# Attention scores of a core's own tokens as fp32r hi and lo products, the two heads of a pair issued in turn into two banks

## The edit

- The scores of units 0 to 7 become three fp32r products per head, of `q_hi`, `q_lo`, `kT_hi` and `kT_lo`. The two heads, which lie in the upper and the lower 64 rows of the array, are issued in turn, one into `work[0]`, the other into the second half of `gate_bank`.
- GpSimd makes `q_hi` and `q_lo` of each unit in its own share of step `att n`, in two buffers; VectorE makes `kT_lo` once.
- TensorE waits for these, and for the rows that VectorE reads from `gate_bank`; a following `gates` step waits until VectorE has read the scores.
- Both heads' scores are issued at the head of the unit; the wait between them is gone. Sample units stay in fp32, but also go into two banks.
- The lo rows of the gates are copied straight into `f_row` and `i_row`, which frees the memory of `f_lo` and `i_lo`.

```diff
+    score_bank = [work[0][:, 0:KEYS], gate_bank[:, KEYS:2 * KEYS]]
...
@@ gpsimd
+            elif step == "att" and n < 2 * GRP:
+                j, queries, _, _, _ = unit(n)
+                if n == 0:
+                    pool.wait_ge(qs_sb, 4)
+                if n >= 2:
+                    pool.wait_ge(S_ps, n - 1)
+                pool.tensor_copy(q_hi[n % 2][:], qa[:, j, queries]).then_inc(q_split, 1)
+                pool.wait_ge(q_split, 2 * n + 1)
+                pool.tensor_tensor(q_lo[n % 2][:], qa[:, j, queries], q_hi[n % 2][:], ALU.subtract).then_inc(q_split, 1)
...
@@ scalar
-                act.activation(f_lo[:, 0:w], gate_bank[LO_ROWS + F_ROWS:LO_ROWS + F_ROWS + HEADS, 0:w], ACT.Copy)
-                act.activation(i_lo[:, 0:w], gate_bank[LO_ROWS:LO_ROWS + HEADS, 0:w], ACT.Copy).then_inc(gates_lo, 1)
+                act.activation(f_row[:, 0:w], gate_bank[LO_ROWS + F_ROWS:LO_ROWS + F_ROWS + HEADS, 0:w], ACT.Copy)
+                act.activation(i_row[:, 0:w], gate_bank[LO_ROWS:LO_ROWS + HEADS, 0:w], ACT.Copy).then_inc(gates_lo, 1)
...
-                act.activation(kT[:], work[0][:, 0:3 * P], ACT.Copy)
+                act.activation(kT_hi[:], work[0][:, 0:3 * P], ACT.Copy).then_inc(kT_split, 1)
...
@@ tensor
-        def scores(u, g):
+        def scores(u):
             j, queries, r, keys, tile = unit(u)
-            k_from = kT_dec[:] if tile == 2 else kT[:, tile * P:tile * P + KEYS]
-            d, S = slice(g * HD, (g + 1) * HD), work[0][:].rearrange("p (g k) -> p g k", g=KVH)
-            return pe.matmul(S[0:r, g, 0:sum(keys)], qa[d, j, queries], k_from[d, :], start=True, stop=True)
+            halves = [(slice(g * HD, (g + 1) * HD), score_bank[g]) for g in range(KVH)]
+            if tile == 2:
+                for d, out in halves:
+                    ins = pe.matmul(out[0:r, 0:sum(keys)], qa[d, j, queries], kT_dec[d, :], start=True, stop=True)
+                return ins
+            k, hi, lo = slice(tile * P, tile * P + KEYS), q_hi[u % 2], q_lo[u % 2]
+            for n, (q, keys_of) in enumerate(((hi, kT_hi), (lo, kT_hi), (hi, kT_lo))):
+                for d, out in halves:
+                    ins = pe.matmul(out[:], q[d, :], keys_of[d, k], start=n == 0, stop=n == 2)
+            return ins
...
                 if s >= 1:
                     pe.wait_ge(row_v, (s - 1) * ROW_V + 2)
+                if in_gate_bank["scores"]:
+                    pe.wait_ge(soft_v, (in_gate_bank["scores"] - 1) * SOFT_V + 2)
...
             elif step == "att":
                 if n < UNITS:
                     pe.wait_ge(kT_sb, 1)
+                    pe.wait_ge(kT_split, 2)
+                    if n < 2 * GRP:
+                        pe.wait_ge(q_split, 2 * n + 2)
                     if n >= 1:
                         pe.wait_ge(soft_v, (n - 1) * SOFT_V + 2)
-                    scores(n, 0).then_inc(S_first, 1)
+                    pe.wait_ge(row_v, in_gate_bank["set"] * ROW_V + 2)
+                    in_gate_bank["scores"] = n + 1
+                    scores(n).then_inc(S_ps, 1)
...
-                if n < UNITS:
-
-                    pe.wait_ge(S_first, n + 1)
-                    scores(n, 1).then_inc(S_ps, 1)
...
@@ vector
+            elif step == "kT" and n == 0:
+                dve.wait_ge(kT_split, 1)
+                dve.tensor_tensor(kT_lo[:], work[0][:, 0:3 * P], kT_hi[:], ALU.subtract).then_inc(kT_split, 1)
```

More of the change, by code:

```diff
@@ L294, in program @@
     w_gate, wg_raw = area("w_gate", [P, KC, P], F32R), area("wg_raw", [P, KC, P // 2])
-    f_lo, i_lo = area("f_lo", [HEADS, BLK]), area("i_lo", [HEADS, BLK])
+    kT_lo = area("kT_lo", [P, 3 * P], F32R)
     area = Place(nc, GATE_AREA, X_AREA)
@@ L324, in program @@
     kva = [area(f"kva{n}", [P, 2 * P]) for n in range(4)]
-    kT = area("kT", [P, 3 * P])
+    kT_hi = area("kT_hi", [P, 3 * P], F32R)
     x_raw_main = Place(nc, area.next, SCRATCH_AREA)("x_raw_main", [P, KC, MT])
@@ L329, in program @@
     probsT = area("probsT", [P, 2, 2, P])
-    kT_dec, cache_v = area("kT_dec", [P, KEYS_DEC]), area("cache_v", [WINDOW, P])
+    q_hi, q_lo = ([area(f"{name}{n}", [P, P], F32R) for n in (0, 1)] for name in ("q_hi", "q_lo"))
+    kT_dec = area("kT_dec", [P, KEYS_DEC])
     negdist, negdist_dec = area("negdist", [P, 2, KEYS]), area("negdist_dec", [DECQ, KEYS_DEC])
@@ L371, in program @@
     tops = area("tops", [P, 7, 2])
+    cache_v = area("cache_v", [WINDOW, P])
     TOP, NEG, SINK, SUM, SINK_EXP, DEN, SHARE = range(7)
@@ L403, in program @@
     kva_ps, kva_sb, qs_ps, qs_sb, kT_ps, kT_sb, o_step = sems("kva_ps kva_sb qs_ps qs_sb kT_ps kT_sb o_step")
-    S_first, S_ps, soft_v, soft_a, PT_ps, PT_sb, oT_done, oT_hi, oT_lo = sems("scores_first scores_ps soft_v soft_a probsT_ps probsT_sb oT_ps oT_hi oT_lo")
+    S_ps, soft_v, soft_a, PT_ps, PT_sb, oT_done, oT_hi, oT_lo = sems("scores_ps soft_v soft_a probsT_ps probsT_sb oT_ps oT_hi oT_lo")
+    q_split, kT_split = sems("q_split kT_split")
     bc_ps, bc_v, bc_a, n_made = sems("bc_ps bc_v bc_a n_made")
@@ L679, in _ @@
                 w = DEC if n == SET_DEC else BLK
+                if n >= 1:
+                    act.wait_ge(cols_done, n)
                 act.wait_ge(gates_ps, n + 1)
-                act.activation(f_lo[:, 0:w], gate_bank[LO_ROWS + F_ROWS:LO_ROWS + F_ROWS + HEADS, 0:w], ACT.Copy)
-                act.activation(i_lo[:, 0:w], gate_bank[LO_ROWS:LO_ROWS + HEADS, 0:w], ACT.Copy).then_inc(gates_lo, 1)
+                act.activation(f_row[:, 0:w], gate_bank[LO_ROWS + F_ROWS:LO_ROWS + F_ROWS + HEADS, 0:w], ACT.Copy)
+                act.activation(i_row[:, 0:w], gate_bank[LO_ROWS:LO_ROWS + HEADS, 0:w], ACT.Copy).then_inc(gates_lo, 1)
             elif step == "w":
@@ L849, in project @@
             return ins
-        def scores(u, g):
+        def scores(u):
             j, queries, r, keys, tile = unit(u)
-            k_from = kT_dec[:] if tile == 2 else kT[:, tile * P:tile * P + KEYS]
-            d, S = slice(g * HD, (g + 1) * HD), work[0][:].rearrange("p (g k) -> p g k", g=KVH)
-            return pe.matmul(S[0:r, g, 0:sum(keys)], qa[d, j, queries], k_from[d, :], start=True, stop=True)
+            halves = [(slice(g * HD, (g + 1) * HD), score_bank[g]) for g in range(KVH)]
[8 more added lines that the diff above has]
+            return ins
+        in_gate_bank = {"scores": 0}
         in_small_bank = {}
@@ L878, in _ @@
                     pe.wait_ge(row_v, (s - 1) * ROW_V + 2)
+                if in_gate_bank["scores"]:
+                    pe.wait_ge(soft_v, (in_gate_bank["scores"] - 1) * SOFT_V + 2)
+                in_gate_bank["set"] = s
                 for c in range(KC):
@@ L1169, in _ @@
                 dve.wait_ge(gates_lo, s + 1)
-                dve.tensor_tensor(f, gate_bank[F_ROWS:F_ROWS + HEADS, 0:w], f_lo[:, 0:w], ALU.add).then_inc(row_v, 1)
-                dve.tensor_tensor(i, gate_bank[0:HEADS, 0:w], i_lo[:, 0:w], ALU.add).then_inc(row_v, 1)
+                dve.tensor_tensor(f, gate_bank[F_ROWS:F_ROWS + HEADS, 0:w], f, ALU.add).then_inc(row_v, 1)
+                dve.tensor_tensor(i, gate_bank[0:HEADS, 0:w], i, ALU.add).then_inc(row_v, 1)
                 dve.wait_ge(row_v, v + 1)
@@ L1287, in _ @@
                     at = soft[u % 2][0:r, :, 0:sum(keys)]
-                    S = work[0][:].rearrange("p (g k) -> p g k", g=KVH)[0:r, :, 0:sum(keys)]
                     far = negdist_dec[:] if tile == 2 else negdist[:, tile, :]
@@ L1298, in _ @@
                         slope = 2.0 ** (-(GRP * g + j + 1) * 8.0 / AH)
-                        dve.scalar_tensor_tensor(at[:, g, :], far, slope, S[:, g, :], ALU.mult, ALU.add).then_inc(soft_v, 1)
+                        dve.scalar_tensor_tensor(at[:, g, :], far, slope, score_bank[g][0:r, 0:sum(keys)], ALU.mult, ALU.add).then_inc(soft_v, 1)
                     dve.wait_ge(soft_v, v + 2)
```

## What the kernel has to compute

```python
def _swa_attention(qb, kb, vb, q_pos, k_pos, sinks):
    s = jnp.einsum('bnqkgd,bnskd->bnkgqs', qb, kb) * (ATT_HEAD_DIM ** -0.5)   # scores: head dimension 64
    ...
    s = s - slopes * dist                      # ALiBi
    s = jnp.where(mask, s, -jnp.inf)           # chunk-causal window of 128 keys
    sink = sinks.astype(f32).reshape(KV_HEADS, GQA_GROUP)[None, None, :, :, None]
    mx = jnp.maximum(jnp.max(s, axis=-1), sink)
    p = jnp.exp(s - mx[..., None])
    den = jnp.sum(p, axis=-1) + jnp.exp(sink - mx)
    o = jnp.einsum('bnkgqs,bnskd->bnqkgd', p / den[..., None], vb)
```

## Baseline

| what | us |
|---|---|
| time, median of 3 runs (lowest, highest) | 610.05 (608.86, 610.52) |
| span of the profiled execution, its slowest core | 607.7 |
| spans of all cores | 602.4 to 607.7 |
| TensorE busy | 580.3 (95%) |
| GpSimd busy | 112.2 (18%) |
| share of the chain of waits that is TensorE | 89% |
| share of that chain in the score products (L856) | 2.1% |
| starts of neighbouring fp32r products of 256 columns (gates, L884 and L885) | 180.19, 180.30, 180.42, 180.54 |
| waits of TensorE for the sums of squares (L873 for L623) | 3.4 in 2 waits, longest 1.8 |

### Profiler output for the unedited kernel

How to read it: one execution, slowest core, us unless ns; L and a number is a source line. 1 busy time by engine, 2 the same in 40 slices (tenths; PEclk the granted TensorE clock), 3 DMA queues, 4 the chain that set the end, 5 groups by cost and what they waited for, 6 DMA issues and landing times.

```text
span 607.7 us, 9923 instructions; the slowest of 8 cores (602.4 to 607.7 us)
## 1 busy us (share of the span) xinstructions
PE 580.3 (95%) x3895; PEld 518.3 (85%) x3895; DVE 360.8 (59%) x726; ACT 278.5 (46%) x535; POOL 112.2 (18%) x100
## 2 busy tenths in 40 slices
PE   1898999999999999999999999999999999999993
PEld 1887787777777777889879889999999999999992
DVE  3885647474766557535254347698888455355464
ACT  4874434243343336223156457565555344354562
POOL 0504211203040404000001414332222010010021
PEclk9999899999999999999999999999999999999996
DMA  8774602020202020200305605375555555555401
GB/s 207 258 208 93 202 0 71 2 70 1 71 1 71 1 70 1 72 0 27 139 1 172 212 1 208 105 258 191 175 185 191 179 181 184 192 174 188 159 2 71
DMA packets 26206, 69.77 MB, mean 115 GB/s; under 512 B 2752, under 2 KB 11624, under 8 KB 25264
## 3 DMA queue, kind: packets, MB, share of 16 engines
q1 hardware_dynamic: 26160, 69.14, 35.4%
HBM read 67.37 MB, written 1.86 MB: 114 GB/s over the span
## 4 chain that ended last, share of the span: by engine, by line
PE 89%; DVE 3%; DMA 3%; ACT 2%; POOL 1%; issue 0%; SPq 0%; DVEq 0%; ACTq 0%; POOLq 0%
PE bank L100 25%; PE bank L102 24%; PE bank L101 24%; PE state_sums L946 3%; PE bank L856 2%; DMA group_raw<-w_group 2%; PE bank L1001 1%; PE bank L884 1%; PE bank L885 1%; POOL x_sq L623 1%; DMA x_raw<-x_pre 1%; DVE group_lo L1153 1%; PE bank L1012 1%; PE bank L921 1%; PE bank L1065 1%; PE bank L873 1%
## 5 line engine op out<-in xcount | busy, mean ns | idle before, releaser
L100 PE MATMUL bank<-kv_hi,x_hi 128*128 128x512 f32 x272 | 111.5, 410 | 0.0
L1369 DVE TENSOR_TENSOR slab_lo<-slab_raw,slab_hi 128x1024 fp32r<-128x1024 f32 x76 | 103.6, 1385 | 11.8 <-ACT slab_hi L802 11.8
L102 PE MATMUL bank<-kv_hi,x_lo 128*128 128x512 f32 x272 | 107.9, 397 | 0.0
L101 PE MATMUL bank<-kv_lo,x_hi 128*128 128x512 f32 x272 | 107.6, 396 | 0.0
L802 ACT ACTIVATE slab_hi<-slab_raw 128x1024 fp32r<-128x1024 f32 x82 | 85.1, 1054 | 35.3 <-DMA slab_raw<-slabs 34.9
L100 PE MATMUL bank<-h_hi,slab_hi 128*128 128x260 f32 x320 | 90.6, 283 | 0.0
L102 PE MATMUL bank<-h_hi,slab_lo 128*128 128x260 f32 x320 | 90.5, 283 | 0.0
L101 PE MATMUL bank<-h_lo,slab_hi 128*128 128x260 f32 x320 | 90.3, 282 | 0.0
L623 POOL TENSOR_TENSOR x_sq<-x_sq 128x512 f32<-128x512 f32 (+3 forms) x32 | 50.4, 1574 | 186.9 <-ACT x_sq L658 167.5
L102 PE MATMUL bank<-u_hi,slab_lo 128*128 128x260 f32 x256 | 72.4, 283 | 0.0
L100 PE MATMUL bank<-u_hi,slab_hi 128*128 128x260 f32 x256 | 72.4, 283 | 0.0
(11 more groups left out here) (310 smaller groups left out, 1072.4 us busy)
## 6 DMA issues: line engine op xcount, KB each, us to landing
slab_raw<-slabs SPq DMA_DIRECT2D x82, 512.0 KB, 4.3
x_raw<-x_pre SPq DMA_DIRECT2D x14, 512.0 KB, 5.0
group_raw<-w_group SPq DMA_DIRECT2D x6, 1024.0 KB, 8.4
kv_raw<-w_kv SPq DMA_DIRECT2D x8, 512.0 KB, 10.4
x_raw_main<-x_main SPq DMA_DIRECT2D x2, 520.0 KB, 8.2
x_raw<-x_main SPq DMA_DIRECT2D x2, 520.0 KB, 4.6
x_now<-x_main SPq DMA_DIRECT2D x1, 1040.0 KB, 8.6
y<-x_now SPq DMA_DIRECT2D x4, 260.0 KB, 2.2
```

The lines of the kernel that those rows point to most:

```text
L100: pe.matmul(out, w_hi, x_hi, start=first, stop=False)
L101: pe.matmul(out, w_hi, x_lo, start=False, stop=False)
L102: return pe.matmul(out, w_lo, x_hi, start=False, stop=last)
L1369: dve.tensor_tensor(slab_lo[n % RING][:], slab_raw[n % RING][:], slab_hi[n % RING][:], ALU.subtract).then_inc(slab_lo_made, 1)
```

## Timing with the edit

Run time went up by 4.2%.

The changed kernel took 634.57 us (median of 4, 634.25 to 636.33) against 609.59 us: 1.0424 times the kernel before, 95% interval 1.0404 to 1.0444. That is 25 us slower, inside the forecast range and 6.6 us above its centre.

The account below looks back on a forecast made before the run. The prediction took TensorE to bound the kernel: 610 us plus 21 of stalls plus 1 at the gates less 6.7 saved gives 625, plus 3 for the clock 628 us, range 619 to 637.

Parts of the forecast that it names:

- GpSimd is the engine that TensorE waits for, since its share runs in order: At units 0, 2, 4 and 6: the split stands behind four sums of squares of a later block, so TensorE stalls.
- 1.0 us behind the sums: On GpSimd: the two split operations on 128x128, with two semaphores, add an estimated 1.0 us after the last sum.
- The other outcome that it named: At the scores: GpSimd's rough spans overstate the sums, splits are ready, only shorter scores remain, about 604 us; faster 0.05.
- Stalls of 4.0, 4.7, 4.4 and 7.8 us, 21 us in all: TensorE before the scores of units 0, 2, 4 and 6, from its earlier arrival times; odd units find their split ready.
- A lower clock behind the stalls, 3 us in all: TensorE after the four waits: a lowered granted clock may cost up to 2.5 us each; 3 us added in all.
- a row of 1.3 us lost behind a short gap: Profile before, 63 to 66 us: granted clock 0.57 after an idle gap near 60 us, 1.3 us lost.
- Eight units give back 6 us: Scores of eight units: 0.5 us each assumed for six fp32r products, against 1.25 us for two fp32 heads; 6 us saved.
- the sample units 0.7: Four sample units, now without a wait between their heads, save perhaps 0.7 us.
- the gates take 1: Gates after unit 0 wait about 1 us for VectorE to read the scores.
- Nothing later absorbs it: Sums start after ScalarE's squares, which follow the same block's values, so the stall returns in each block and stays.

## Afterwards

### Why the prediction was right, and where it was too small

The main cause of the 25 us: GpSimd makes the hi and lo parts of the queries (the split) in its own place in the list of steps, behind four sums of squares of a later block, and TensorE waits 24.8 us in all for them before the scores of units 0, 2, 4 and 6. With the split alone moved ahead of the sums the same kernel took 603.3 us instead of 634.6; with the split and the wait alone added to the old scores it took 646.6 us. The parts add up within their uncertainty, each taken from a run or a trace of its own:

| part | us |
|---|---|
| TensorE waiting for the split at four units (trace of the changed kernel, slowest core) | +24.8 |
| lower clock behind these waits (changed kernel less the same with unused products filling the waits, 1.0424 - 1.0305 of 609.6) | +7.3 (give or take 2.6) |
| shorter scores, less the new wait at the gates (kernel with the split ahead, 0.990) | -6.1 (give or take 2.7) |
| sum | +26.0 |
| measured | +25.0 |

Point by point:

- *GpSimd is the engine that TensorE waits for, since its share runs in order.* Right. In the changed kernel the split of unit 2 begins at 115.95 us, where the last sum ends, and TensorE resumes 0.2 us after it has ended, 1.0 us behind the sums as the prediction estimated. The other outcome that it named, that GpSimd's recorded spans overstate the sums and the split is ready in time, did not come. The Trainium skill, "PSUM — Partial Sum Buffer", section "Engine vs sequencer instructions", says that GpSimd's queue is strictly first in, first out; the trace agrees: every query was there at 46 us and the buffer of unit 2 was free when the scores of unit 0 ended at 80.38 us, and the split of unit 2 still came behind sums that ran from 109.19 to 115.95 us.
- *Stalls of 4.0, 4.7, 4.4 and 7.8 us, 21 us in all.* Too small: 5.5, 5.5, 5.5 and 8.4 us, 24.8 in all. (By its own rows the first two come to 3.9 and 4.6 us; and unit 4, taken as unit 2, was put in at 4.4. This changes little.) The failed step is that TensorE would arrive when it did before. At units 2, 4 and 6 the sums are timed not by TensorE but by VectorE, which first ends its softmax and its gate rows, then copies the columns (`cols`), after which ScalarE scales the values and squares the next block. At unit 2 it took 14.9 us from the norm's product (at 86.06 us before and 91.44 us after) to that copy, before and after alike, as these timelines of VectorE show (before, then after):

```profile
100.92 0.18 DVE L1218 COPY cols<-bank 128x28 f32<-128x28 f32 x1
```

```profile
106.32 0.18 DVE L1246 COPY cols<-bank 128x28 f32<-128x28 f32 x1
```

  At units 4 and 6 the same stretch also agrees to 0.1 us. TensorE saved 0.9 us in the odd unit before, came 0.9 us earlier (at unit 2 20.1 us behind the norm's product, where it had been 21.0), and waited 0.9 us longer: the gain of units 1, 3 and 5 went back into the next wait. With the old scores and the wait alone, where nothing shortens the odd units, the same three waits were 4.4, 4.4 and 7.2 us. At unit 0 the core that the prediction was read from was an exception: TensorE reached these scores 3.0 us before that core's sums ended, on the other seven cores 4.6 to 5.2 us before; only this core ran at a granted clock of 0.57 shortly before (63 to 66 us). In the changed kernel seven of the eight cores waited 5.4 to 6.0 us there.
- *A lower clock behind the stalls, 3 us in all.* The mechanism was right, the size was not: about 7 us. The four waits were followed by 4.2 to 5.4 us each at the lower level, 19 us in all, and when TensorE computed unused products during the waits the granted clock stayed at 1.00 and the kernel took 628.0 us. The prediction had a row of 1.3 us lost behind a short gap, named up to 2.5 us each and then added less than a third of that. This term and the stalls, each about 4 us too small, account for the distance of 6.6 us from the forecast within the uncertainty above; no larger errors cancelled.
- *Eight units give back 6 us, the sample units 0.7, the gates take 1.* Nearly right. In the traces a unit is 0.9 us shorter and the four sample units save 1.6 us together, the gates after unit 0 take 1.0 us; the kernel with the split ahead gained 6.1 us in all, which includes the gates. The six products of a unit take 0.55 us at full clock, where 0.5 had been assumed, and the product behind the unit another 0.2 us less (0.23 us instead of 0.43).
- *Nothing later absorbs it.* Right: behind unit 7 the trace of the changed kernel runs 24.6 us late at the next update of the state (222.60 against 198.02 us), and up to 351 us the gap closes only by the 1.6 us that the sample units save.

### What to carry to other kernels

Before work is handed to an engine that is mostly idle (GpSimd was busy for 18%), look at what stands ahead of it in that engine's own order at the moment when it is needed, and whether its inputs allow an earlier place: here the same instructions made the kernel 31 us slower in one place than in the other (634.6 against 603.3 us). When a wait is added to the engine that bounds the kernel, price the wait and the slower clock behind it apart, and check which engine times the releaser: time saved ahead of such a wait may only lengthen it.

### What the runs showed of the hardware

- The two heads of a pair ran at the same time in the two halves of the array. In the timeline of TensorE at unit 1 of the changed kernel each row holds the two heads' products and is no longer than a single product (0.28 us at the gates; the first row, 0.38 us, is as long as each of its two). The last two rows start as far apart as two single products of 256 columns at the gates (0.12 us), the first two 0.22 us:

```profile
97.38 0.38 PE L878 MATMUL bank<-kT_hi,q_hi 64*128 64x256 f32 x2
97.60 0.28 PE L878 MATMUL bank<-kT_hi,q_lo 64*128 64x256 f32 x2
97.72 0.28 PE L878 MATMUL bank<-kT_lo,q_hi 64*128 64x256 f32 x2
```

  The Trainium skill, "TensorEngine Tiling (Array Packing)", section "Key Properties", says that different tiles can load weights and multiply in parallel; the trace agrees for two halves of 64 rows.
- How long the clock stayed low behind a wait differed between two kernels: 5.3 us behind unit 2's wait of 5.5 us in the changed kernel, 9.5 us behind the shorter wait there (4.4 us) in the kernel with plain fp32 scores on either side of the value products and transposes. The runs do not show why.
